# Attention: where ScalarE forms the high parts of two operands

### What does this kernel compute?

```python
def chunk_band_attention(h, w_q, rel_table, w_o, k_band, v_band, valid):
    bsz, seq, _ = h.shape
    nc = seq // CHUNK
    q = (h @ w_q).reshape(bsz, nc, CHUNK, ATTN_HEADS, HEAD_DIM)
    s = jnp.einsum('bcqhd,bckhd->bchqk', q, k_band).astype(jnp.float32)
    s = s * (HEAD_DIM ** -0.5) + relative_bias(rel_table).astype(jnp.float32)[None, None]
    s = jnp.where(valid[None, :, None, None, :], s, NEG_INF)
    p = jax.nn.softmax(s, axis=-1).astype(h.dtype)
    o = jnp.einsum('bchqk,bckhd->bcqhd', p, v_band).reshape(bsz, seq, D_MODEL)
    return o @ w_o
```

### What does the change do?

In the second half of the values' product ScalarE forms two chunks of the query operand's high part after each weight tile, as soon as that tile's product has released them, and VectorE's low parts wait for those same releases; before, the eight chunks came after the last copies of the values. In pair 6 the first two high parts of the output's operand stand behind ScalarE's copies k = 0 and k = 2, and four behind k = 4; before, three stood ahead of the copies and three behind them.

```diff
-    def att_turned_act(act, p):
+    def att_turned_act(act, p, beside={}):
+
         for k in (0, 2, 4):
             src = ps[S_T[(5 * p + k) % 2]]
             act.wait_ge(s_tp, 5 * p + k + 1)
@@
                 act.activation(pt[:, k // 2, 0:512], src[:, :], ACT.Copy).then_inc(s_pa, 1)
+            if k in beside:
+                beside[k]()
@@
         for half in range(2):
             for q in range(4):
                 split_hi(act, W_V2 + 4 * half + q + 4)
-            act.wait_ge(s_wuse, W_V2 + 4 * half + 4)
+                act.wait_ge(s_wuse, W_V2 + 4 * half + q + 1)
+                if half == 1:
+                    fold_hi(act, "q2", 2 * q, "g2", 32)
+                    fold_hi(act, "q2", 2 * q + 1, "g2", 32)
             for tc in range(4):
                 act.activation(vs[:, tc, half * 512:(half + 1) * 512], ps[B_TOK[half][tc]][:, :], ACT.Copy,
                                scale=RS4[:, tc:tc + 1]).then_inc(s_ve, 1)
-        for c in range(8):
-            fold_hi(act, "q2", c, "g2", 32)
         split_hi(act, W_Q2 + 4)
         att_exp_act(act, 0)
         for p in range(7):
             split_hi(act, W_Q2 + p + 5)
+            att_turned_act(act, p, {0: lambda: x_hi(act, "o2", 0, qTs[:, 0, :]),
+                                    2: lambda: x_hi(act, "o2", 1, qTs[:, 1, :])} if p == 6 else {})
             if p == 6:
-                for c in range(3):
-                    x_hi(act, "o2", c, qTs[:, c, :])
-            att_turned_act(act, p)
-            if p == 6:
-                for c in range(3, 6):
+                for c in range(2, 6):
                     x_hi(act, "o2", c, qTs[:, c, :])
@@
-        dve.wait_ge(s_wuse, W_Q2)
         for c in range(8):
+            dve.wait_ge(s_wuse, W_V2 + 4 + c // 2 + 1)
             fold_lo(dve, "q2", c, "g2", 32)
```

### What did one profiled run look like?

How to read it: one execution, slowest core, us unless ns; L and a number is a source line. 1 busy time by engine, 2 the same in 40 slices (tenths; PEclk the granted TensorE clock), 3 DMA queues, 4 the chain that set the end, 5 groups by cost and what they waited for, 6 DMA issues and landing times.

```text
span 2733.0 us, 37679 instructions
## 1 busy us (share of the span) xinstructions
PE 2632.6 (96%) x14489; PEld 2369.8 (87%) x14489; DVE 1662.2 (61%) x3033; ACT 1077.9 (39%) x1759; POOL 908.4 (33%) x510
## 2 busy tenths in 40 slices
PE   8799999899999999999999999999999989999998
PEld 6668889899999999999999988988889766888887
DVE  5654799988888987888888655620215064640112
ACT  5334334345555543333333443432323254542331
POOL 2322310014444442233333035244441412344442
PEclk9999999999999999999999999999999999999999
DMA  4222336568999988999999432132332321232321
GB/s 133 91 87 71 100 97 185 158 195 297 344 353 347 339 302 307 353 345 338 349 347 339 168 118 93 62 109 97 95 94 69 108 86 47 83 103 93 100 93 54
DMA packets 235473, 488.47 MB, mean 179 GB/s; under 512 B 85128, under 2 KB 135192, under 8 KB 235040
## 3 DMA queue, kind: packets, MB, share of 16 engines
q1 hardware_dynamic: 198432, 351.83, 39.9%
q0 software_dynamic: 36864, 134.23, 13.5%
HBM read 442.98 MB, written 42.88 MB: 178 GB/s over the span
## 4 chain that ended last, share of the span: by engine, by line
PE 82%; DVE 14%; ACT 2%; issue 1%; DMA 1%; SPq 0%; POOL 0%; ACTq 0%; DVEq 0%; POOLq 0%
PE ps L293 25%; PE ps L294 25%; PE ps L295 25%; PE ps L1656 3%; DVE wl L282 2%; DVE ti L1516 1%; PE ps L474 1%; DVE ti L1511 1%; PE ps L2447 1%; DVE tv L1514 1%; PE ps L2532 1%; DVE oh L1602 1%; DVE slot L1614 1%; DVE sR L1512 1%; DVE bp L1584 1%
## 5 line engine op out<-in xcount | busy, mean ns | idle before, releaser
L274 ACT ACTIVATE wh<-wraw 128x1024 fp32r<-128x1024 f32 x487 | 513.8, 1058 | 1190.5 <-PE ps L295 1154.3
L293 PE MATMUL ps<-Xh,wh 128*128 128x384 f32 (+2 forms) x2336 | 868.7, 372 | 34.2 <-DVE wl L282 18.2
L282 POOL TENSOR_TENSOR wl<-wraw,wh 128x1024 fp32r<-128x1024 f32 x217 | 529.0, 2444 | 967.2 <-ACT wh L274 967.2
L294 PE MATMUL ps<-Xl,wh 128*128 128x384 f32 (+2 forms) x2336 | 828.1, 355 | 0.0
L295 PE MATMUL ps<-Xh,wl 128*128 128x384 f32 (+2 forms) x2336 | 825.6, 353 | 0.0
L293 PEld LDWEIGHTS ps<-Xh,wh 128*128 128x128 f32 x2336 | 447.1, 191 | 80.4 <-issue 19.4
L295 PEld LDWEIGHTS ps<-Xh,wl 128*128 128x128 f32 x2336 | 446.2, 191 | 40.0
L294 PEld LDWEIGHTS ps<-Xl,wh 128*128 128x128 f32 x2336 | 447.8, 192 | 37.6
L282 DVE TENSOR_TENSOR wl<-wraw,wh 128x1024 fp32r<-128x1024 f32 x270 | 329.4, 1221 | 141.6 <-ACT wh L274 135.1
L293 PE MATMUL ps<-Hh,wh 128*128 128x384 f32 x1024 | 344.9, 337 | 2.7 <-ACT gl L1709 1.6
L294 PE MATMUL ps<-Hl,wh 128*128 128x384 f32 x1024 | 344.1, 336 | 0.0
(11 more groups left out here) (305 smaller groups left out, 3291.1 us busy)
## 6 DMA issues: line engine op xcount, KB each, us to landing
wraw<-in_uT SPq DMA_DIRECT2D x128, 512.0 KB
wraw<-in_v SPq DMA_DIRECT2D x128, 512.0 KB
wraw<-in_up SPq DMA_DIRECT2D x128, 512.0 KB
gA_scratch<-gl SPq DMA_DIRECT2D x122, 192.0 KB
gl<-gA_scratch SPq DMA_DIRECT2D x122, 192.0 KB
gG_scratch<-gbuf SPq DMA_DIRECT2D x64, 256.0 KB
lg<-gG_scratch SPq DMA_DIRECT2D x128, 128.0 KB
wraw<-in_w_q SPq DMA_DIRECT2D x24, 512.0 KB
```

What stands on the lines that cost most here:

```text
L274: act.activation(wh[:, n % 4, :], wraw[:, n % 4, :], ACT.Copy).then_inc(s_wh, 1)
L282: pool.tensor_tensor(wl[:, n % 4, :], wraw[:, n % 4, :], wh[:, n % 4, :].bitcast(F32), ALU.subtract).then_inc(s_wl, 1)
L293: pe.matmul(o, ah, bh, start=start, stop=False)
L294: pe.matmul(o, ah, bl, start=False, stop=False)
```

### How long did it take before?

| what | before |
|---|---|
| median of 3 runs | 2734.02 us (2729.78 to 2736.46) |
| the profiled execution, its own time | 2734.72 us |
| the profiled execution, span | 2733.0 us |
| TensorE matmul busy | 2632.6 us (96%) |
| TensorE weight load busy | 2369.8 us (87%) |
| VectorE busy | 1662.2 us (61%) |
| ScalarE busy | 1077.9 us (39%) |
| GpSimd busy | 908.4 us (33%) |

### What was expected?

The prediction took TensorE, busy 96% of the span, to bound the kernel. It summed 0.2 us at the query product and 1.56 us in pair 6 to 1.8 us off 2734.02, or 2732.2 us, range 2728 to 2736.5 us.

### Faster or slower?

New time over old: 0.9983, so close to no change.

| | before | after |
|---|---|---|
| median, 19 runs of each | 2732.38 us (2728.30 to 2736.46) | 2726.86 us (2724.49 to 2731.98) |
| ratio, 95% interval | | 0.9983 (0.9977 to 0.9990) |
| span of the profiled execution | 2733.0 us | 2725.2 us |

The change makes the kernel faster by a factor of 0.9983; of 2732.38 us that is 4.6 us, with an interval of 2.7 to 6.3 us.

What follows compares the result with a forecast made beforehand.

Steps and rivals of the forecast that it cites:

- TensorE bounds the kernel, and only its standing still counts: Whole kernel: TensorE is busy 96% of the span, so the change counts only where it shortens a stretch of TensorE standing still.
- At the query product only 0.2 us come: Between values' and query product: two high parts still precede the four copies, so TensorE starts near 2187.9, 0.2 us gained.
- In pair 6 the copy starts 1.56 us earlier: Pair 6: with the copy ahead of three high parts, TensorE's next transposes start 1.56 us earlier; GpSimd's low parts finish before use.
- The 1.56 us pass on unchanged: Behind pair 6's wait: the 1.56 us gained there should pass on to the scores and the output product.
- the term for pair 6: Pair 6's share of the forecast gain: 1.56 us, from the copy starting ahead of the high parts.
- The sum, 1.8 us, and 2732.2 us: Whole kernel: 0.2 + 1.56 = 1.8 us off 2734.02, giving 2732.2 us; chance of staying within 0.3% 0.91.
- the starting point: Time of the kernel before from which the forecast subtracted its gain: 2734.02 us.
- the query wait: TensorE's wait between the values' product and the query product, forecast to shorten by 0.2 us.
- The way to the other side: Two high parts delay the copies, moved low parts slow GpSimd: about 1 us lost, pair 6's 1.56 not arriving, 2735 us.

### Why the prediction missed the size

The main cause of the measured outcome is the wait of TensorE in pair 6, and it counts twice. Putting ScalarE's copy ahead of the high parts cuts that wait from 2.38 to 0.82 us, 1.56 us; and behind the shorter wait TensorE keeps its full clock, which shortens the stretch to the pair's product with the values from 5.06 to 3.86 us, 1.20 us more. With the 0.33 us that the moves in the query part bring, these add up to 3.09 us; from the end of the values' product to the output product the traces differ by 3.05 us, of 4.6 us measured (2.7 to 6.3).

- *TensorE bounds the kernel, and only its standing still counts.* Half right. TensorE does bound this stretch, but what it loses is not only standing still: its matmuls behind the wait were slow as well.
- *At the query product only 0.2 us come, not the 5.00 us of the eight high parts, because the last two stand ahead of the copies and the fourth copy frees the bank.* Right in mechanism and nearly in size: the wait went from 5.07 to 4.74 us, 0.33 us, and a copy ends it. The copies ended 4.69 us behind the values' product, where 4.7 were forecast; TensorE started 0.05 us behind the last one (2182.66, 2182.71), where 0.2 us had been allowed. With this part alone the kernel took 2732.28 us against 2733.10, a ratio of 0.9998 (0.9986 to 1.0009).
- *In pair 6 the copy starts 1.56 us earlier, and the wait shrinks by that.* Right to the hundredth, 2.38 to 0.82 us. GpSimd's six low parts end at 2289.02 + 7.48 = 2296.50, and TensorE, in the output product from 2293.77, shows no wait for them.
- *The 1.56 us pass on unchanged.* This is the step that failed: the term for pair 6 was 1.56 us, and it measured 1.56 + 1.20 = 2.76 us. The prediction took the durations behind the wait as fixed, without a reason, though the trace of the kernel before had the sign: eight transposes ahead of the wait took 1.03 us, twelve behind it 2.84. From the first of the twelve to the product with the values the mean granted clock was 0.66. With the copies left in their old order, but TensorE kept busy in the wait by 18 transposes whose result is not used, the clock behind it was 1.00 and the stretch took 3.85 us, so the clock alone is worth 1.2 us. In all four traced executions with the open wait of 2.38 us the clock fell, in all four with a wait of 0.82 us or a filled one it did not. With pair 6's part of the change alone the kernel took 2729.79 us against 2733.10, a ratio of 0.9987 (0.9973 to 1.0000).
- *The sum, 1.8 us, and 2732.2 us.* The direction was right and the change is within 0.3%, but 1.8 us lies under the interval of 2.7 to 6.3, and the median under the range of 2728 to 2736.5 us. Of the 5.3 us between the forecast and the median of 2726.86, 1.6 us are the starting point (2734.02 of three runs, 2732.38 of nineteen), which no reading of the rows could have mended, 1.2 us the clock in pair 6, and 0.1 us the query wait. The remaining 2.4 us are not accounted for. Of the ratio's 4.6 us the trace explains 3.05, and the difference lies within the interval.
- *The way to the other side: low parts moved under the values' product slow GpSimd.* It did not happen. GpSimd's subtraction took 2.40 or 2.35 us beside them, as before; VectorE was the one that was held up, without cost (below).

The two profiled spans differ by 7.8 us, and this is not the change's gain. 5.05 us of it is the time at which the values' product ends, and in eight executions that point lay anywhere from 2175.65 to 2183.02 us. In five of them the code up to there is that of the kernel before, and they alone spread from 2176.83 to 2183.02 us, so one pair of executions tells nothing of the change here. Part of this spread is the clock again, at other places: ahead of the changed part, thirty matmuls took 7.82 us in the kernel before (from 2119.18, at a clock of 0.78) and the same thirty 6.22 us in the changed one (from 2115.75, at 1.00).

The Trainium skill (TensorE: Matmul & The Clock Gate, Part 1) says that the array's clock passes either all pulses or half of them, 2.4 or 1.2 GHz, by how busy TensorE has lately been. By that page a slow stretch follows from what TensorE did ahead of it and not from the order of the copies; the trace agrees, with 1.00 behind the filled wait and 0.66 behind the open one.

### What carries over to other kernels?

Price a wait of the bounding engine with what stands behind it: if the matmuls there show a lower granted clock, removing the wait can give back the slow stretch as well, here 1.2 us on top of 1.56. Read the clock at that place and do not go by the length of the wait: ahead of the query product a wait cut from 5.07 to 4.74 us left the half clock behind it (0.76 over 6.97 us). Work that is moved under other work helps only as far as the next release lets it: of 5.00 us of high parts 0.33 us came back, because the copies that free the bank kept their place at the end. And compare stretches between two marks inside the kernel, not spans, when the difference sought is smaller than what one execution differs from the next.

### What did the runs show of the hardware that was not expected?

The wait of 2.38 us in pair 6 was followed by half the clock in four of four executions, and the one of 0.82 us in none of three. But the length of a wait does not decide it alone. In an earlier part of the program every one of the eight executions has a wait of 2.37 to 2.41 us, and the 5 us behind it ran at a clock of 1.00 in all eight. Here it is in the kernel before, with its window:

```profile
533.99 0.55 PE L1673 MATMUL ps<-ident,slot 128*128 128x128 f32 x3 [2.41 <-DVE slot L1632]
```
```profile
533.99:538.99 5.00, 5.00 (x30) 5.00 (x31) 4.79 (x15) 0.66 (x2) 0.00 (x0) 1.00 0.93 283
```

And the clock also fell where TensorE had hardly waited. In the kernel before, sixteen matmuls of one output column each stand from 2386.71 to 2388.49 us, with 0.25 us of idle time ahead of them, and the thirty matmuls behind them took 7.84 us at a clock of 0.78. In six of the eight executions these thirty took 7.78 to 7.85 us, in the other two 6.21 and 6.24. What separates the places and executions where the clock falls from the others, no run here tests.

VectorE's low parts, moved beside GpSimd's subtraction, were held up by it. The timeline after, one weight tile of the values' second half:

```profile
2168.33 2.40 POOL L282 TENSOR_TENSOR wl<-wraw,wh 128x1024 fp32r<-128x1024 f32 x1 [3.04 <-ACT wh L274]
2168.97 2.31 DVE L559 SCALAR_TENSOR_TENSOR Xl<-hT,vec,Xh 128x512 fp32r<-128x512 f32 x1 [2.47 <-ACT Xh L554]
```

The low part begins while GpSimd works and takes 2.31 us, to 2171.28, where GpSimd ends at 2170.73; in the kernel before, eight of them took 5.39 us, 0.67 each. GpSimd keeps its 2.40 us. This fits a VectorE that stands until GpSimd is done and then does its own work. Nothing waited for it here: the last low part ended at 2179.84 + 2.92 = 2182.76, and TensorE, which started at 2182.71, uses it as the last of eight chunks. The Trainium skill (SBUF — State Buffer, "SBUF: two separate sides") says that a VectorE operation with two inputs from SBUF and a GpSimd operation that reads SBUF lock each other out of a shared pair of ports for a whole instruction; the 2.31 us here agree with it.
